# Cross-attention memory of an 8-core layer: loaded turned, its norm split between the weights and the projections

**Profile.** The page is one execution under the profiler, slowest core; times in us unless marked ns, Lnnn a source line. Parts: engine busy times, 40 slices in busy tenths (PEclk is TensorE's granted clock), DMA queues, the critical chain, the costliest instruction groups (busy, mean ns, idle before and its releaser), DMA issues.

```text
span 343.0 us, 4325 instructions; the slowest of 8 cores (339.1 to 343.0 us)
## 1 busy us (share of the span) xinstructions
PE 325.9 (95%) x1731; PEld 271.8 (79%) x1731; DVE 245.9 (72%) x273; ACT 204.8 (60%) x250; POOL 11.4 (3%) x24
## 2 busy tenths in 40 slices
PE   2999999999999999999999999999999999999692
PEld 1788988865589989999888888888888888887671
DVE  1765577994877597867597556369989787868743
ACT  5664445328853954763748547476977757566702
POOL 3000101000000000000000000000200000000000
PEclk9999999999999999999999999999999999999988
DMA  7999991007219999996699963359999999999401
GB/s 163 325 331 329 333 333 47 1 12 267 89 46 294 242 223 352 333 305 231 203 290 309 314 234 122 122 203 302 328 328 327 347 336 333 333 339 342 161 0 63
DMA packets 13253, 82.27 MB, mean 240 GB/s; under 512 B 1712, under 2 KB 1712, under 8 KB 4144
## 3 DMA queue, kind: packets, MB, share of 16 engines
q1 hardware_dynamic: 13232, 81.99, 74.2%
HBM read 81.46 MB, written 0.52 MB: 239 GB/s over the span
## 4 chain that ended last, share of the span: by engine, by line
PE 64%; issue 28%; DVE 3%; DMA 1%; ACT 1%; POOL 1%; SPq 0%; POOLq 0%; DVEq 0%; ACTq 0%
PE PS L1061 13%; PE PS L1063 13%; PE PS L1062 13%; PE PS L1069 9%; PE PS L1116 2%; PE PS L1125 2%; PE PS L1122 2%; PE PS L1249 2%; DMA wk_raw<-wk_first 1%; DVE kconv L741 1%; PE PS L1366 1%; POOL cols L407 1%; PE PS L1312 1%; PE PS L1118 1%; PE PS L1156 1%
## 5 line engine op out<-in xcount | busy, mean ns | idle before, releaser
L688 DVE TENSOR_TENSOR rlo<-raw,rhi 128x2048 fp32r<-128x2048 f32 x61 | 138.6, 2288 | 27.1 <-ACT rhi L421 26.9
L421 ACT ACTIVATE rhi<-raw 128x2048 fp32r<-128x2048 f32 x61 | 116.4, 1915 | 28.4 <-PE PS L1063 9.7
L1061 PE MATMUL PS<-rhi,THL 128*128 128x512 f32 (+1 forms) x144 | 55.9, 388 | 0.0
L1062 PE MATMUL PS<-rlo,THL 128*128 128x512 f32 (+1 forms) x144 | 55.0, 382 | 0.0
L1063 PE MATMUL PS<-rhi,THL 128*128 128x512 f32 (+1 forms) x144 | 55.0, 382 | 0.0
L1063 PEld LDWEIGHTS PS<-rhi,THL 128*128 128x128 f32 x144 | 27.0, 188 | 5.8
L1061 PEld LDWEIGHTS PS<-rhi,THL 128*128 128x128 f32 x144 | 27.1, 188 | 5.8 <-issue 0.4
L1062 PEld LDWEIGHTS PS<-rlo,THL 128*128 128x128 f32 x144 | 27.1, 188 | 5.3
L1061 PE MATMUL PS<-rhi,ATH 128*128 128x512 f32 x44 | 18.3, 415 | 3.9 <-DVE ATL L1020 3.9
L741 DVE SCALAR_TENSOR_TENSOR kconv<-kpre,rear,kconv 128x512 f32<-128x512 f32 x24 | 17.8, 751 | 5.3 <-ACT kconv L465 4.7
L1061 PE MATMUL PS<-SH,rhi 128*128 128x512 f32 (+7 forms) x64 | 20.5, 321 | 0.0
(11 more groups left out here) (214 smaller groups left out, 598.4 us busy)
## 6 DMA issues: line engine op xcount, KB each, us to landing
raw<-gate SPq DMA_DIRECT2D x11, 1024.0 KB, 11.0
raw<-up SPq DMA_DIRECT2D x11, 1024.0 KB, 11.4
raw<-down SPq DMA_DIRECT2D x11, 1024.0 KB, 13.3
raw<-xn SPq DMA_DIRECT2D x4, 1024.0 KB, 17.3
raw<-wog SPq DMA_DIRECT2D x4, 1024.0 KB, 10.9
raw<-wv SPq DMA_DIRECT2D x4, 1024.0 KB, 13.5
raw<-mk SPq DMA_DIRECT2D x4, 1024.0 KB, 16.4
raw<-wout SPq DMA_DIRECT2D x4, 1024.0 KB, 8.3
```

Source lines behind the costliest of these rows:

```text
L421: sc.activation(rhi[HSLOT[m]][:, :], raw[SLOT[m]][:, :], ACT.Copy).then_inc(hi_ready, 1)
L688: v.tensor_tensor(rlo[SLOT[m]][:, :], raw[SLOT[m]][:, :], rhi[HSLOT[m]][:, :].bitcast(F32), ALU.subtract).then_inc(lo_ready, 1)
L1061: mm(dst, wh, xh, start=first and k == 0, stop=False)
L1062: mm(dst, wh, xl, start=False, stop=False)
```

**Old kernel.**

- time, median of 3 runs: 347.07 us (346.88 to 347.64)
- profiled execution: its time: 344.74 us
- its span on the slowest core: 343.0 us
- TensorE busy: 325.9 us (95%)
- VectorE busy: 245.9 us (72%)
- ScalarE busy: 204.8 us (60%)
- GpSimd busy: 11.4 us (3%), 24 instructions
- low part of one chunk, VectorE: 2288 ns
- high part of one chunk, ScalarE: 1915 ns

**Computes.**

```python
def rmsnorm(x, g):
    xf = x.astype(F32)
    xf = xf * lax.rsqrt(jnp.mean(xf * xf, axis=-1, keepdims=True) + EPS)
    return (xf * g.astype(F32)).astype(x.dtype)

def cross_attn(xn, memn, w_q, w_kv, w_o):          # memn: 1 x 256 x 1024
    q = (xn @ w_q).reshape(Bsz, S, X_HEADS, X_DH)   # 4 heads of 256
    k, v = jnp.split(memn @ w_kv, 2, axis=-1)
    ...
    s = jnp.einsum('bshd,bmhd->bhsm', q, k).astype(F32) * (X_DH ** -0.5)
    p = jax.nn.softmax(s, axis=-1).astype(v.dtype)
    o = jnp.einsum('bhsm,bmhd->bshd', p, v).reshape(Bsz, S, D)
    return o @ w_o

    memn = rmsnorm(mem, norm_mem)
    h = h + mlstm_mix(rmsnorm(h, norm_mix[i]), ...)
    h = h + cross_attn(rmsnorm(h, norm_x[i]), memn, x_w_q[i], x_w_kv[i], x_w_o[i])
    h = h + swiglu(rmsnorm(h, norm_ffn[i]), f_w_gate[i], f_w_up[i], f_w_down[i])
    return rmsnorm(h, norm_final)
```

**Modification.** The host lays the memory out turned (1024 features by 256 rows) and sends the norm weights as a column per partition. ScalarE squares the whole turned memory and makes the high part with the norm weight as its scale, VectorE the low part likewise. GpSimd folds the squares from 2048 columns to 256 in three additions, TensorE sums them over the partitions behind the last state product, and VectorE and GpSimd form the inverse rms of each row of the memory. TensorE spreads it over the partitions behind the first value head; VectorE multiplies the keys by it on the way out of PSUM (a ScalarE copy before), and ScalarE scales the values by it in the copy that it made before.

```diff
...
@@ -147,9 +147,8 @@
         squares = sb_at("squares", [P, CHUNK], a2 + 4 * H * PRE + 8192)
         QF = sb_at("QF", [P, H * P], a2 + 4 * H * PRE + 8192)
         diag = sb_at("diag", [R, 2, H * P], a2 + 4 * H * PRE + 12288)
-        mrows = sb_at("mrows", [P, MT, D], a2)
-        mgain = sb_at("mgain", [P, D], a2 + 8192)
-        mjunk = sb_at("mjunk", [P, D], a2 + 12288)
+        mraw = sb_at("mraw", [P, KT, M], a2)
+        msq = sb_at("msq", [P, KT * M], a2 + 8192)
         MH, ML = (sb_at(n, [P, KT, M], a2 + 4 * H * PRE + i * 8192, F32R) for i, n in enumerate(("MH", "ML")))
         rowbuf = sb_at("rowbuf", [P, D], a2)
         probs = sb_at("probs", [P, D], a2 + 4096)
...
@@ -261,7 +261,7 @@
         O_BANK = [5, 6]
         S_BANK = [7, 4, 5]
         ZT_BANK = [0, 1, 2, 3, 6, 7, 4, 5]
-        MEM_BANKS = PS[:, 0:2, :]
+        MSS_PS, RBM_PS = PS[:, 7, 0:MT], PS[:, 7, M:2 * M]
         TURN_BANKS = PS[:, 3:5, :]
         ROW_BANKS = PS[:, 0:2, :]
         PV_BANKS = PS[:, 5:7, :]
@@ -360,6 +360,7 @@
             load(2)
             load(3)
             sp.dma_start(rear[:, :], t["rear"]).then_inc(cols_loaded, 16)
+            sp.dma_start(nmem[:, :], t["nmem"]).then_inc(cols_loaded, 16)
             load(4)
             load(5)
             sp.dma_start(resid[:, :], t["x_own"]).then_inc(resid_loaded, 16)
@@ -367,8 +368,7 @@
                 if n == AT["wv", 1]:
 
                     sp.wait_ge(k_conv, 2 * H)
-                    sp.dma_start(mrows[:, :, :], t["mem"].rearrange("(t p) d -> p t d", p=P)).then_inc(mem_loaded, 16)
-                    sp.dma_start(mgain[:, :], t["gain_mem"].to_broadcast([P, D])).then_inc(mem_loaded, 16)
+                    sp.dma_start(mraw[:, :, :].rearrange("p k m -> p (k m)"), t["mem"]).then_inc(mem_loaded, 16)
                 if n == AT["wv", 3]:
 
                     sp.wait_ge(s_hi, TT)
@@ -403,6 +403,11 @@
             pool.wait_ge(const_ready, 11)
             gp.tensor_tensor(fold[0:4 * H, :], ident[0:4 * H, 0:2 * H], ident[0:4 * H, 2 * H:4 * H], ALU.add).then_inc(const_ready, 1)
             for i, (dst, src) in enumerate(ROOTS):
+                if i == R_ROOT + 1:
+                    pool.wait_ge(mem_sq, 1)
+                    for n in (1024, 512, 256):
+                        gp.tensor_tensor(msq[:, 0:n], msq[:, 0:n], msq[:, n:2 * n], ALU.add).then_inc(mem_folded, 1)
+                        pool.wait_ge(mem_folded, {1024: 1, 512: 2, 256: 3}[n])
                 pool.wait_ge(mean_ready, i + 1)
                 gp.tensor_tensor(dst, src, half_neg[:, 0:dst.shape[1]], ALU.pow).then_inc(root_ready, 1)
 
...
@@ -538,16 +543,10 @@
                     hi_to(AT["xn", 2 + c // 4] + 1)
                 scores_hi(c)
 
-            act.wait_ge(mem_loaded, 32)
-            for m in range(MT):
-                if m:
-                    act.wait_ge(mem_sq, m)
-                sc.activation(mjunk[:, :], mrows[:, m, :], ACT.Square, accum_out=mss[:, m:m + 1]).then_inc(mem_sq, 1)
-
-            def mem_split(m):
-                act.wait_ge(mem_turned, m + 1)
-                sc.activation(MH[:, :, m * P:(m + 1) * P], flat(MEM_BANKS).rearrange("p (k n) -> p k n", k=KT),
-                              ACT.Copy).then_inc(mem_hi, 1)
+            act.wait_ge(mem_loaded, 16)
+            sc.activation(msq[:, :], flat(mraw), ACT.Square).then_inc(mem_sq, 1)
+            for k in range(KT):
+                sc.activation(MH[:, k, :], mraw[:, k, :], ACT.Copy, scale=nmem[:, k:k + 1]).then_inc(mem_hi, 1)
 
             for j in range(KT):
                 if j >= 3:
@@ -556,14 +555,11 @@
                 if j == 0:
                     act.wait_ge(s_done, TT)
                 sc.activation(ZH[:, j, :], PS[:, ZT_BANK[j], :], ACT.Copy, scale=nmix[:, j:j + 1]).then_inc(zt_hi, 1)
-                if j == 4:
-                    mem_split(0)
                 if j == 5:
 
                     act.wait_ge(den_summed, 1)
+                    act.wait_ge(mem_folded, 1)
                     sc.activation(den_rows[:, :], PS[0:2, DEN_ROW_BANK, :], ACT.Copy).then_inc(den_copied, 1)
-                if j == 6:
-                    mem_split(1)
             for b in range(2):
                 hi_to(AT["wv", 2 * b + 1] + AHEAD)
                 product_wait(act, "wv", 2 * b + 1)
@@ -571,19 +567,13 @@
                     sc.activation(probs[:, h * DV:(h + 1) * DV], ROW_BANKS[:, h // 2, (h % 2) * DV:(h % 2 + 1) * DV], ACT.Square,
                                   accum_out=nss[:, h:h + 1]).then_inc(num_sq, 1)
 
-            def kv_copy(i):
-
-                product_wait(act, *(("mk", i) if i < 4 else ("mv", 2 * (i - 4) + 1)))
-                if i == 0:
-                    act.wait_ge(den_summed, 1)
-                if i < 4:
-                    sc.activation(KM[:, 2 * i:2 * i + 2, :], PS[:, KV_BANK[i][0], :].rearrange("p (k m) -> p k m", k=2),
-                                  ACT.Copy).then_inc(kv_ready, 1)
-                else:
-                    b = i - 4
-                    for m in range(MT):
-                        ins = sc.activation(VM[:, m, b * BANK:(b + 1) * BANK], PS[:, KV_BANK[i][m], :], ACT.Copy)
-                    ins.then_inc(kv_ready, 1)
+            def values_copy(b):
+
+                product_wait(act, "mv", 2 * b + 1)
+                act.wait_ge(root_ready, MEM_ROOT)
+                for m in range(MT):
+                    ins = sc.activation(VM[:, m, b * BANK:(b + 1) * BANK], PS[:, KV_BANK[4 + b][m], :], ACT.Copy, scale=mrs[:, m:m + 1])
+                ins.then_inc(mv_ready, 1)
 
             def turn_split(i, b):
 
@@ -596,20 +586,18 @@
                 sc.activation(probs[:, :], resid[:, :], ACT.Square, accum_out=hss[:, i:i + 1]).then_inc(row_sq, 1)
 
             hi_to(AT["mk", 0] + AHEAD)
-            kv_copy(0)
+            act.wait_ge(mem_spread, 1)
+            sc.activation(rbm[:, :], RBM_PS, ACT.Copy).then_inc(rbm_ready, 1)
             turn_split(0, 0)
             hi_to(AT["mk", 1] + AHEAD)
-            kv_copy(1)
             turn_split(0, 1)
             hi_to(AT["mk", 2] + AHEAD)
-            kv_copy(2)
             hi_to(AT["wout", 2] + AHEAD)
             turn_split(1, 0)
             hi_to(AT["wout", 3] + AHEAD)
             turn_split(1, 1)
             row_square(0)
             hi_to(AT["mk", 3] + AHEAD)
-            kv_copy(3)
             hi_to(AT["xq", 3] + AHEAD)
             sc.preload_act_table_set("natural_log_exp_and_others")
             act.wait_ge(root_ready, ROW_ROOT)
...
@@ -897,11 +885,12 @@
                 if c in (3, 6):
                     lo_to(AT["xn", 2 + c // 5] + 1)
 
-            def mem_lo_part(m):
-                dve.wait_ge(mem_hi, m + 1)
-                v.tensor_tensor(ML[:, :, m * P:(m + 1) * P], flat(MEM_BANKS).rearrange("p (k n) -> p k n", k=KT),
-                                MH[:, :, m * P:(m + 1) * P].bitcast(F32), ALU.subtract).then_inc(mem_lo, 1)
-
+            def mem_rest():
+
+                for k in range(KT):
+                    dve.wait_ge(mem_hi, k + 1)
+                    v.scalar_tensor_tensor(out=ML[:, k, :], in0=mraw[:, k, :], scalar=nmem[:, k:k + 1], in1=MH[:, k, :].bitcast(F32),
+                                           op0=ALU.mult, op1=ALU.subtract).then_inc(mem_lo, 1)
 
             for j in range(KT):
                 if j >= 3:
@@ -909,15 +898,10 @@
                 dve.wait_ge(zt_hi, j + 1)
                 v.scalar_tensor_tensor(out=ZL[:, j, :], in0=PS[:, ZT_BANK[j], :], scalar=nmix[:, j:j + 1],
                                        in1=ZH[:, j, :].bitcast(F32), op0=ALU.mult, op1=ALU.subtract).then_inc(zt_lo, 1)
-                if j == 1:
-                    dve.wait_ge(mem_sq, MT)
-                    mean(mms, mss, 1.0 / D)
-                    dve.wait_ge(root_ready, MEM_ROOT)
-                    for m in range(MT):
-                        v.scalar_tensor_tensor(out=mrows[:, m, :], in0=mrows[:, m, :], scalar=mrs[:, m:m + 1], in1=mgain[:, :],
-                                               op0=ALU.mult, op1=ALU.mult).then_inc(mem_scaled, 1)
-                if j in (4, 6):
-                    mem_lo_part((j - 4) // 2)
+                if j == 3:
+                    mem_rest()
+            dve.wait_ge(mem_summed, 1)
+            mean(mms, MSS_PS, 1.0 / D)
 
             dve.wait_ge(gain_loaded, 64)
             dve.wait_ge(o_tanh, 2)
@@ -965,10 +949,20 @@
                     dve.wait_ge(resid_ready, 2 * i + b + 1)
                     v.tensor_tensor(rowbuf[:, at_b], resid[:, at_b], gains[1 + i][:, at_b], ALU.mult).then_inc(row_ready, 1)
 
+            def keys_take(i):
+
+                product_wait(dve, "mk", i)
+                dve.wait_ge(rbm_ready, 1)
+                v.tensor_tensor(KM[:, 2 * i:2 * i + 2, :], PS[:, KV_BANK[i][0], :].rearrange("p (k m) -> p k m", k=2),
+                                rbm[:, :].unsqueeze(1).to_broadcast([P, 2, M]), ALU.mult).then_inc(mk_ready, 1)
+
+            keys_take(0)
             turn_lo_part(0, 0)
```

(65 more changed lines are left out.)

**Forecast.** TensorE was taken to bound the stretch: 1.7 us of transposes removed, some 0.4 us of new instructions added, about 0.4 us of wait, leaving about 0.9 us gained. Forecast 346.1 us, 80% range 345.2 to 347.2.

**After the run.** Faster: a run takes 0.62% less time than it did.

| | before | after |
|---|---|---|
| time, median | 347.07 us (9 runs, 346.40 to 348.05) | 345.74 us (9 runs, 344.42 to 346.67) |
| ratio of after to before, 95% interval | | 0.9938 [0.9909, 0.9967] |
| profiled execution: its time, span of the slowest core | 344.74, 343.0 us | 345.93, 344.2 us |
| TensorE, VectorE, ScalarE busy | 325.9, 245.9, 204.8 us | 330.7, 246.9, 204.3 us |
| GpSimd busy | 11.4 us | 16.7 us |

What follows compares the result with a forecast made beforehand.

Steps and rivals of the forecast that it cites:

- TensorE bounds this part, so only its own instructions count: From 119 to 135 us TensorE is always busy; other engines and the DMA queue matter only by making it wait.
- The bursts are worth 1.7 us: Two bursts of eight transposes of the memory leave TensorE, each costing 0.85 us, together 1.7 us.
- The four new instructions cost some 0.4 us: Two one-column sums and two transposes of the inverse rms join TensorE, at 0.11 us each, some 0.4 us.
- The second value head waits about 0.4 us for the inverse rms: At the second value head TensorE waits for VectorE's mean and GpSimd's power, about 0.4 us.
- TensorE was to reach the last step of the first value head at 134.7 us: TensorE, earlier than before, arrives there at about 134.7 us, so no wait there or a few tenths.
- VectorE's mean was to follow its last remainder at about 134.5 us: VectorE's queue, with eight pieces at about 480 ns each (3.8 us), was added up to its last remainder at about 134.5 us.
- the 0.70 us assumed: GpSimd's power for the inverse rms, ahead of the second value head, was put at 698 ns.
- The net of about 0.9 us: Whole change: about 1.3 us less TensorE work, less the second head's wait of about 0.4 us, leaves about 0.9 us gained.
- VectorE falls behind and the kernel gets slower: In value heads and key products VectorE falls 2 us behind, TensorE waits more than it saves: 347.9 us; chance of slower 0.09.

**Why the prediction was right in its direction and short of the first measurement.**

The main cause: TensorE was busy for all of this part of the kernel, and the change took two bursts of eight 128x128 transposes off it, 0.85 us each, and put 0.63 us of shorter instructions back. From state product 4 (the fifth of eight, `j` = 4) to the first key product, the stretch meant below, TensorE took 30.31 us before and, at the full clock too, 29.22 and 29.23 us in the two later traces of the changed kernel, 1.09 us less. With fourteen of the sixteen transposes left out of the kernel before, and nothing else changed, the time fell by 1.66 us (1.24 to 2.11); with sixteen put back into the changed kernel it rose to 1.24 us (0.62 to 1.83) above the kernel before.

The step that failed is the wait that was put against the gain: 0.4 us for the second value head, where the traces show none. With it the forecast gain came to 0.9 to 1.0 us, without it to 1.3 us; the ratio of the first comparison, nine runs of each kernel, says 2.1 us. The wait explains a part of this gap and not all of it; the rest stays open, as said below. What was forecast, and what came:

- **TensorE bounds this part, so only its own instructions count.** Right. The broadcast load of 0.5 MB put back into the changed kernel left the ratio at 0.9980 [0.9968, 0.9992], beside 0.9976 [0.9964, 0.9988] without it. The larger share of GpSimd (5.7 us instead of 1.4 us in the stretch) and the extra pieces on VectorE cost nothing that shows: the terms of TensorE below add up to the stretch's difference within 0.01 us.
- **The bursts are worth 1.7 us.** Right: from product 4 to the denominators' sums (behind product 5) it went from 8.10 to 7.23 us and from product 6 to product 7 from 4.46 to 3.62 us, together 1.71 us.
- **The four new instructions cost some 0.4 us.** Too low. The term was sized by the pitch of a 128x128 transpose, 0.11 us, and the two spreading transposes kept to it: they added 0.20 us to the value heads (11.81 us in the later traces instead of 11.61 us). The two sums did not. A transpose shows as one weight load of 141 ns and one matmul; the trace has four loads of 192 ns and four matmuls for the two sums, and from the last state product to the turn of the denominators it took 4.13 us instead of 3.70 us. Together 0.63 us. The kernel before had sums of the same kind, four of them as eight matmuls in 0.95 us, and by that row two would have been put at 0.5 us:

```profile
35.96 0.95 PE L1095 MATMUL PS<-ones,sqsum 128*128 128x1 f32 x8
```

- **The second value head waits about 0.4 us for the inverse rms.** Wrong, and the step that failed: GpSimd's power ends at 135.63 us, and TensorE asks for it only at 135.93 us. Three times behind this term were off. TensorE was to reach the last step of the first value head at 134.7 us. In the kernel before that step starts at 136.61 us, and 1.7 us less and 0.2 us of sums more make 135.1 us. In the changed kernel it starts at 135.67 us, which is 135.33 us in the times of the kernel before, as the stretch began 0.34 us later:

```profile
136.61 0.28 PE L1061 MATMUL PS<-rhi,ZH 128*128 128x256 f32 x1
```

```profile
135.67 0.28 PE L1057 MATMUL PS<-rhi,ZH 128*128 128x256 f32 x1
```

VectorE's mean was to follow its last remainder at about 134.5 us. It came at 133.79 us, which is 133.45 us in the times of the kernel before. Of this lead 0.6 us is that the eight pieces overlap and take 3.2 us instead of 3.8 us; VectorE even sat idle for 0.22 us before that remainder, behind ScalarE's copy of the last state product. GpSimd's power took 1.54 us, more than twice the 0.70 us assumed, and used most of that lead up.

- **The net of about 0.9 us.** The two mis-sized terms, 0.2 us too little added and 0.4 us of wait too much, make it 0.2 us short of the stretch's 1.09 us; that it came so near is partly luck, as they have opposite signs. In two later comparisons of the same two kernels, 0.83 us (0.41 to 1.24) and 1.04 us (0.41 to 1.66), the 0.9 us holds. The first comparison, 0.9938 [0.9909, 0.9967], has 1.1 us as its lower end: the sum without the wait (1.3 us, or 1.1 us with the new instructions at 0.63 us) reaches it, and the 0.9 us does not. Neither reaches the 2.1 us.
- **VectorE falls behind and the kernel gets slower**, the way to the other side. It did not happen: in the stretch VectorE is busy for 25.09 us instead of 26.26 us. Two scalings of 1.28 us and two remainders of 1.22 us went, 3.2 us of pieces came, and 0.6 us more of its work on weight chunks falls inside the stretch. The keys' 0.69 us pieces wait for TensorE's products. The price given to this way, 347.9 us, is 0.1 us above what 1.3 us saved and 2 us waited make.

What stays open is the surplus of the first comparison: about 1 us by its ratio, 0.2 us by the medians of all its runs, which differ by 1.33 us. Its interval and those of the two later comparisons, 0.9976 [0.9964, 0.9988] and 0.9970 [0.9952, 0.9988], share only 0.9964 to 0.9967, some 1.2 us. The two profiles show no place for a surplus: over the eight cores, the median time behind the first key product is 196.7 us before and 196.9 us in the changed kernel, and the median time ahead of product 4 is 114.5 and 116.4 us. The changed kernel's granted clock was lower there (0.975 and 0.959 on the two dies) than in any of the later profiles of either kernel, but its stretch took 29.22 to 29.36 us on the eight cores, so in that execution the work taken off TensorE was worth no more than 1.09 us there. Whether a lower clock makes the change worth more elsewhere was not tried, since both later comparisons ran near 0.99. The scatter of the method is part of it: the kernel before against itself gave 1.0017 [1.0001, 1.0033], off by 0.6 us with no change at all.

**What to carry to other kernels.**

Where TensorE shows no idle time, price a change by the start times of its instructions on either side of what goes, and let the other engines count only through a wait; a layout that the host can turn for nothing takes the turning off the busy engine. Norm weights can ride in a copy's scale, and a row's inverse rms can be applied behind the product, so that the chain that forms it leaves the path. For an instruction that is new, take the price from a row of the same kind, with all the loads and matmuls that it leaves there (a sum by a column of ones took 0.21 us of TensorE here, a transpose 0.11 us), and for pieces in a row take the pitch, not the duration of one. A wait has two ends: work out when the waiting engine arrives from its own rows, as carefully as when the awaited result is ready.

**What the hardware showed that was not expected.**

GpSimd's power of a 128x2 tile took 698 ns on average at three places of the kernel before, but 1.54 us for the memory in the changed kernel, while its two later ones still took 0.70 us. The later traces of the changed kernel have 1.54 or 1.55 us at the same place; the cause stays open. It left 0.3 us to spare.

GpSimd's additions of 1024, 512 and 256 columns took 2380, 1293 and 733 ns. VectorE's subtraction of 2048 columns takes 2288 ns, so GpSimd needs about twice the time for a column. The Trainium skill, page "GPSIMD Engine Reference", section 3.1, has 4497 ns on GpSimd and 2293 ns on VectorE for an addition of 2048 columns. The traces agree: VectorE's 2288 ns is measured, and GpSimd's 2048 columns would take about 4.55 us, an estimate from 2380 ns for 1024 columns and 1.09 us for each 512 more.
